# The opening of a two-layer hybrid trunk: modulation sums kept in PSUM, four early column tiles instead of six, and a new order of the sync engine's loads

**Trace summary.** One profiled execution on the slowest core, in us unless ns is written; L12 is line 12 of the kernel. 1 busy time (PEld: TensorE's weight loads), 2 busy tenths in 40 slices (PEclk: granted clock), 3 DMA queues, 4 the chain that ended last, 5 costly groups with the idle time before them and its releaser, 6 DMA issues.

```text
span 2494.1 us, 36305 instructions
## 1 busy us (share of the span) xinstructions
PE 2335.1 (94%) x12736; PEld 1875.6 (75%) x12736; DVE 1435.8 (58%) x2460; ACT 576.9 (23%) x1114; POOL 1333.2 (53%) x1018
## 2 busy tenths in 40 slices
PE   0798999999999999999998999999999999999996
PEld 0566787877788877777886788787778888787885
DVE  8965654665677775675126155246677776335536
ACT  0211310222233333222024022022232232333001
POOL 6574447544444445555655644654544444554763
PEclk9998999998999999999999999999999999999998
DMA  9855336521122223454315533532222222221532
GB/s 351 307 210 193 121 135 230 172 102 61 67 69 68 72 73 110 155 202 156 100 63 195 197 99 103 184 121 94 69 69 71 73 69 68 69 82 62 193 135 93
DMA packets 94593, 315.92 MB, mean 127 GB/s; under 512 B 10918, under 2 KB 11174, under 8 KB 93382
## 3 DMA queue, kind: packets, MB, share of 16 engines
q1 hardware_dynamic: 86768, 295.46, 34.5%
q10 hardware_dynamic: 7644, 18.16, 2.1%
HBM read 303.86 MB, written 8.39 MB: 125 GB/s over the span
## 4 chain that ended last, share of the span: by engine, by line
PE 70%; DVE 15%; ACT 4%; POOLq 3%; issue 3%; DMA 2%; POOL 2%; DVEq 1%; ACTq 1%; SPq 0%
PE bank L653 14%; PE bank L655 14%; PE bank L654 13%; DVE arena L1715 9%; PE bank L1177 4%; PE bank L1176 4%; PE bank L1175 4%; DVE acc L1715 3%; ACT arena L1205 2%; PE bank L963 2%; PE bank L934 1%; PE bank L617 1%; POOLq L1657 1%; POOL w_lo L1655 1%; DVE tiny L1715 1%
## 5 line engine op out<-in xcount | busy, mean ns | idle before, releaser
L1655 POOL TENSOR_TENSOR w_lo<-ring,w_hi 128x512 fp32r<-128x512 f32 (+1 forms) x632 | 894.5, 1436 | 48.5 <-issue 1.3
L1651 POOL CAST w_hi<-ring 128x1024 fp32r<-128x1024 f32 (+1 forms) x320 | 356.4, 1114 | 1029.9 <-PE bank L655 844.6
L653 PE MATMUL bank<-h_hi,w_hi 128*128 128x512 f32 x1952 | 818.2, 419 | 9.3 <-POOLq L1657 9.3
L655 PE MATMUL bank<-h_hi,w_lo 128*128 128x512 f32 x1952 | 768.3, 394 | 0.0
L654 PE MATMUL bank<-h_lo,w_hi 128*128 128x512 f32 x1952 | 765.5, 392 | 0.0
L653 PEld LDWEIGHTS bank<-h_hi,w_hi 128*128 128x128 f32 x1952 | 370.9, 190 | 91.8 <-issue 15.0
L655 PEld LDWEIGHTS bank<-h_hi,w_lo 128*128 128x128 f32 x1952 | 368.8, 189 | 82.7
L654 PEld LDWEIGHTS bank<-h_lo,w_hi 128*128 128x128 f32 x1952 | 371.0, 190 | 72.5 <-issue 7.2
L1205 ACT ACTIVATE arena<-bank 128x512 f32<-128x512 f32 (+5 forms) x324 | 155.4, 480 | 660.0 <-PE bank L655 217.1
L1715 DVE SCALAR_TENSOR_TENSOR acc<-yT,cact,acc 128x1024 f32<-128x1024 f32 (+1 forms) x144 | 213.2, 1480 | 38.7 <-DMA acc<-in_b_mod 14.7
L1175 PE MATMUL bank<-w_hi,h_hi 128*128 128x512 f32 x448 | 175.7, 392 | 0.8 <-issue 0.8
(11 more groups left out here) (232 smaller groups left out, 2848.0 us busy)
## 6 DMA issues: line engine op xcount, KB each, us to landing
ring<-in_stream SPq DMA_DIRECT2D x352, 512.0 KB, 3.4
yT<-in_stream SPq DMA_DIRECT2D x128, 512.0 KB, 4.6
yT<-in_mod SPq DMA_DIRECT2D x32, 1024.0 KB, 7.8
arena<-in_x ACTq DMA_DIRECT2D x4, 1024.0 KB, 10.3
x_norm<-arena ACTq DMA_DIRECT2D x4, 1024.0 KB, 8.2
arena<-x_norm ACTq DMA_DIRECT2D x4, 1024.0 KB, 10.9
out<-arena SPq DMA_DIRECT2D x3, 1024.0 KB, 3.9
arena<-in_x SPq DMA_DIRECT2D x1, 2048.0 KB, 14.5
```

The costliest lines, as they stand in the source:

```text
L653: mm(PJ[b][:, :], hi, h_hi[:, k, :], start=(k == 0), stop=False)
L655: last = mm(PJ[b][:, :], lo, h_hi[:, k, :], start=False, stop=(k == KT - 1))
L1651: pool.tensor_copy(w_hi[:, par, 0:w], ring[:, slot, 0:w])
L1655: pool.tensor_tensor(w_lo[:, par, at], ring[:, slot, at], w_hi[:, par, at].bitcast(F32), ALU.subtract)
```

**Timings so far.**

| | us |
|---|---|
| median of three runs | 2489.4 |
| profiled execution, whole | 2496.24 |
| its span | 2494.1 |
| TensorE busy | 2335.1 (94%) |
| VectorE busy | 1435.8 (58%) |
| GpSimd busy | 1333.2 (53%) |
| ScalarE busy | 576.9 (23%) |

**Computes.**

```
c_act = silu(c)
for l in range(2):
    shift, scale, gate = split(c_act @ w_mod[l] + b_mod[l], 3)
    h = x * (1.0 + scale) + shift
    p = h @ w_in[l]
    ...                       # compressed/selected/window attention, gated delta rule, stick-breaking
    y = concatenate([y_nsa, y_gdn, y_sb]) @ w_out[l]
    x = layernorm(alpha * x + (1.0 + gate) * y)
```

**Modification.** It touches the opening alone. VectorE keeps the running sums of pieces 1 and 2 in two PSUM banks (`MODS`, banks 5 and 6), which it starts from `acc0` and whose last addition goes back to `acc0`; piece 0 stays in SBUF. The early tiles are 0 to 3, in banks 0 to 3; tiles 4 and 5 become whole column tiles at the start of group 0, ahead of and around the gate sums. With four tiles, splits 0, 1, 6 and 9 are the small columns, 2 to 5 the early tiles at piece 0, 7 and 8 pairs of tiles at piece 1, 10 and 11 pairs at piece 2. The lows 8 to 11 stand ahead of split 8 and the lows 12 to 15 ahead of split 11. The sync engine issues the early loads 6 and 7 behind modulation loads 28 and 31, and the rest behind all of them; its loads for layer 1's modulation (`SIDE_AHEAD`) now begin at column load 8.

```
-SIDE_AHEAD = {12: 7, 13: 10, 14: 13, 15: 16, 16: 18, 17: 22}
+SIDE_AHEAD = {8: 7, 9: 10, 10: 12, 11: 12, 12: 12, 13: 13, 14: 14, 15: 16, 16: 18, 17: 22}
-EARLY = 6
+EARLY = 4
-SMALL_LOADS = (0, 1, 8, 12)
+SMALL_LOADS = (0, 1, 6, 9)
-        XB, EB = bank[4], [bank[0], bank[1], bank[2], bank[3], bank[5], bank[6]]
+        XB, EB, MODS = bank[4], bank[0:4], bank[5:7]
-                    pair, quarter = divmod(j - SMALL_LOADS[2], 4)[::-1]
+                    pair, quarter = divmod(j - SMALL_LOADS[2], 3)[::-1]
-            behind_mod = {6: (0,), 8: (1,), 10: (2,), 12: (3,), 20: (4, 5), 24: (6,), 26: (7,), 28: (8,), 30: (9,)}
+            behind_mod = {6: (0,), 8: (1,), 10: (2,), 12: (3,), 20: (4, 5), 28: (6,), 31: (7,)}
-            for j in range(10, EARLY_LOADS):
+            for j in range(8, EARLY_LOADS):
...
             for i in range(4):                                  # TensorE
                 turn_x(8 + i)
                 early_tile(0, 3, 2 * i, 2 * i + 2)
-            early_tile(0, 4)
-            early_tile(0, 5)
             for k in range(8, 12):
                 early_small(k)
             early_tile(1, 0)
             early_tile(1, 1)
             reduce_piece(2)
-            early_tile(1, 2)
-            turn_x(12)
-            early_tile(1, 3, 0, 2)
...
-            early_tile(1, 5)
+            for i in range(4):
+                turn_x(12 + i)
+                early_tile(1, 2 + i // 2, i % 2 * 2, i % 2 * 2 + 2)
             for k in range(12, 16):
                 early_small(k)
...
                     if early:                                   # TensorE, group 0
-                        pe.wait_ge(S("p_copied"), after("p_copied", 1))
-                        column_tile(0, split_of_group(0, 0) + 2 * EARLY, 0, 0, KT // 4)
+                        load_tile(4)
+                        load_tile(5, 0, KT // 2)
                         gate_sums(0, XB)
-                        column_tile(0, split_of_group(0, 0) + 2 * EARLY, 0, KT // 4, KT // 2)
-                        copied(EARLY - 1)
+                        load_tile(5, KT // 2, KT)
+                        load_tile(6, 0, KT // 2)
                         pe.wait_ge(S("gc_ready"), 1)
...
                         swap_copied(0, kS, 2)                   # ScalarE, group 0
+                        copy_group(4, early_dst[4])
                         swap_copied(1, kW, 4)
+                        copy_group(5, early_dst[5])
...
-                    lows_ahead_of = {2: range(0, 4), 3: range(4, 8), 7: range(8, 12), 12: range(12, 16)}
+                    lows_ahead_of = {2: range(0, 4), 3: range(4, 8), 8: range(8, 12), 11: range(12, 16)}
...
                 for a in range(rows):                           # VectorE
-                    made = stt(sums, mod_ring[:, i % NS, a * w:(a + 1) * w], cact[:, 1, k + a:k + a + 1], sums, M, Ad)
+                    w_a, c_a = mod_ring[:, i % NS, a * w:(a + 1) * w], cact[:, 1, k + a:k + a + 1]
+                    if piece == 0:
+                        made = stt(sums, w_a, c_a, sums, M, Ad)
+                    else:
+                        run = MODS[part][:, :]
+                        made = stt(run if k + a < KT - 1 else sums, w_a, c_a, run if k + a else sums, M, Ad)
```

**Estimate beforehand.** TensorE, busy 94% of the span, was taken to bound the kernel. The terms -1.7 + 4.3 + 8.9 - 5.5 - 0.8 sum to +5.2 us on the median 2489.4, giving 2494.6; range 2491.5 to 2499.5.

**Outcome.** Run time stayed within half a per cent, up by 0.30%.

The changed kernel takes 2497.70 us (median of 6 runs, 2493.82 to 2500.85), the kernel before, on the same chip, 2490.39 (6 runs, 2487.46 to 2492.26): a ratio of 1.0030, 95% interval 1.0021 to 1.0040. It is slower by 7.3 us, where 5.2 were forecast.

A forecast was written before the change was run, and what follows sets the result against it.

The forecast's parts named there:

- Relief in piece 0: GpSimd's split and four lows, no longer disturbed by VectorE's SBUF additions, get shorter: -1.7 us, between 0 and -2.4.
- First gap: End of piece 0: small columns 8 to 11 wait for lows queued behind split 7: +4.3 us (3.8 to 5.5).
- Second gap: Piece 1: lows 12 to 15 stand behind split 10, beside VectorE's twelve additions: +8.9 us (4.1 to 10).
- Gate sums: Tiles 4 and 5 moved later, gate sums behind them without idle or slow matmuls: -5.5 us (-6.5 to -2).
- Idle time before `load_tile(4)`: Sign of being wrong: TensorE waits there for early-tile copies queued behind VectorE's additions; forecast no wait, but close.
- Behind: After compress(0): the second key's swap no longer waits for the rope before it: -0.8 us, at most 2.64.
- Rival B: Short gaps: piece 1 costs 4.1, piece 0's relief is -2.4; sum -0.3 us, 2489.1 us; chance 0.23.
- Rival C: VectorE's chain bounds; faster, 2480 us or 2486, if TensorE idles under 2 us before small column 8; chance 0.13.
- Rival D: Third sums come late, so reduce_piece(2) waits to 145.7: +9.9 us, 2499.3 us; chance 0.09.

The follow-up runs named there:

- experiment three: Changed kernel with all running sums in SBUF again, everything else as changed: 2501.91 us, ratio 1.0050.
- experiment one: Changed kernel with the lows 8 to 11 moved ahead of split 7 and the lows 12 to 15 ahead of split 10: 2487.94 us, ratio 0.9995.
- six: Kernel before, six early tiles kept, with only the lows 8 to 11 put behind split 7: 2491.04 us, ratio 1.0009.
- experiment two: Changed kernel with only the lows 8 to 11 moved ahead of split 7: 2496.05 us, ratio 1.0033.
- four: Changed kernel with early column loads 6 to 9 behind modulation loads 24, 26, 28 and 30, as in the kernel before: 2499.09 us, ratio 1.0035.
- experiment five: Changed kernel with VectorE's twelve additions for layer 1 cut from 1024 to 64 columns: 2493.03 us, ratio 1.0017.
- Experiment seven: Changed kernel with reduce_piece(2) directly behind tile 3, piece 1's tiles later, lows 8 to 11 ahead of split 7, 12 to 15 of split 9: 2482.80 us.
- experiment eight: Experiment seven with the lows 4 to 7 ahead of split 2 as well, against the kernel before: 2483.82 us, ratio 0.9981.

**Why the prediction was right, step by step.**

The steps, read from the stations (before, after, difference):

- *Relief in piece 0, forecast -1.7.* `reduce_piece(1)` 115.32 and 113.10; 0.24 of the 2.2 is an earlier start of the whole, so -2.0. Split and four lows took 95.42 - 86.00 = 9.4 us, forecast 8.9, before 11.2. The Trainium skill, "SBUF — State Buffer", section "Who interferes with whom", would by the prediction's estimate, whose working it does not give, have made the relief 3.5 us larger; the trace does not have that. VectorE additions with one SBUF tensor did not disturb the lows (1.09, 1.09 and 1.27, as with VectorE idle in the first gap), as that section of the Trainium skill says. The fourth low took 1.51 beside the addition at 93.49, which starts a running sum from `acc0` and reads two. In experiment three such additions lengthened a low by 0.15 to 0.24 at 128x512, not by a whole addition. The forecast took the bank's gain for the bank's own speed (692 instead of 1220); but with GpSimd idle an addition with two SBUF tensors takes 0.76 too (at 106.89 in after, between two splits).
- *First gap, forecast +4.3.* From tile 3's end to tile 0: 133.68 - 122.98 = 10.7, before 6.1 without the tiles' own matmuls: +4.6. The idle time was 5.35, forecast 5.4. Experiments one and six show the cause: remove the order or put the cover back, and the loss goes (5.5 us instead of 10.7 in experiment one, although 2.72 of idle time stays before tile 0).
- *Second gap, forecast +8.9.* 164.81 - 133.68 = 31.1, before 21.5: +9.6. The forecast let the rounds run at 0.85 and the lows at 1.50 and 1.68; the rounds had 1.00, the lows 1.74 to 2.03. Two errors of opposite sign; that they nearly cancel is luck.
- *Gate sums, forecast -5.5.* Measured -3.5: `compress(0)` at 207.41, forecast 206.2. The forecast that the gate sums start without a wait held. The mis-sized term is the stretch before them: it left out that the clock stays at 0.50 behind the second gap when tile 0 has begun (stretch 164.80:172.00 at 0.75, 24 matmuls in 7.2 us instead of 5.5), and the 0.69 before column tile 4, for the copy of tile 2. ScalarE could start that copy only when tile 3, the other tile of the pair, had ended at 178.41 + 0.39:

```profile
178.84 1.27 ACT L1196 ACTIVATE arena<-bank 128x512 f32<-128x512 f32 x2 [1.07 <-PE bank L740]
```

Idle time before `load_tile(4)` was one of the prediction's own signs of being wrong. It came, though not by the way named: VectorE's additions ended at 145.62 + 22.24 = 167.86, not at 174, and the copy did not wait for them.

- *Behind, forecast -0.8.* -0.6: the scores are 6.4 later, `compress(0)` 7.0. The size fits, the mechanism is not shown: from `compress(0)` to the second product it is 24.2 us in both kernels, and from there to the scores 8.6 in after and 9.2 before, where experiments one, two and four, with after's code in that stretch, have 8.7 to 9.1.
- *Not forecast.* The rounds of piece 1 took 9.9 us in after's profiled execution and 11.45 in before's. In the ten profiled executions read here the stretch took 9.9 in three (after, experiments one and four) and 11.4 in seven, experiment five among them, whose code up to there is after's. That is 1.6 us of luck in one trace: without it the opening is 6.4 + 1.6 = 8.0 later. The 7.3 of the medians fits that, but its interval (5.2 to 10.0) holds 6.4 as well.

Of the 2.8 between the 5.2 forecast and these 8.0, 2.0 is the one mis-sized term, -5.5 measured at -3.5. Rival B needed a second step of 4.1 and falls with 9.6. Rival C's point of decision was less than 2 us idle before small column 8; it was 5.35. Experiment seven, with gaps of 0.61 and 3.59, does come out 5.2 us under before. But not all of C's chain holds: the wait before the second product stayed 2.62 there, although the twelve additions began at 135.65 instead of 160.39. Rival D falls with third sums at 120.15.

Left open: how much of experiment seven's remaining 3.59 and of the 2.10 before column tile 4 could go if the twelve additions had one SBUF tensor each; why the same rounds run at one or the other level of the clock; and what the new places of layer 1's loads (`SIDE_AHEAD`) do by themselves. None of this was tried.

**What to carry to other kernels.**

When two engines work through queues written out by hand, ask of each entry what it waits for: work that waits for nothing must not stand behind work that is released by the consumer's last instruction, or both engines wait in turn (here 5.35 and 7.89 us). Work taken out of a queue may have been the cover for such an order; price the order again without it. And work made faster on an engine that nobody waits for moves the time only through what it disturbs: here sums that end 20 us sooner (experiment three) were worth about 5 us; the trace shows 4.1 of them, through the load and the engine that they had held up, until another order let them start something sooner.

**What was not expected of the hardware.**

- A low clock behind a gap is cheap or dear by what it falls on. At 0.50, the twelve small matmuls of after, 0.43 us apart, cost at most 0.6 us while GpSimd paced them (only the last group of three could have been shorter, 1.28 us instead of the 0.70 of experiment one). On tiles it cost 1.5 us, behind an idle time of 2.73 (experiment two), and 1.7 in experiment eight.
- An addition with a bank in and out takes 0.75 us at 128x512, a little over the 0.69 with a bank only as input. From start to start it is 11.61 / 14 = 0.83; with two SBUF tensors and GpSimd at work beside it, 18.52 / 16 = 1.16 (experiment three).
- Of four lows in a row with nothing beside them on VectorE, the first two take 1.09 us and the last two 1.27 and 1.28 (the first gap of after); why is not known. So not all of the 1.50 in the earlier trace rows was VectorE's pressure, as the prediction took it.
